# Layer 0's first four tiles normed by halves, rotary tables built on the vector engine, and the conv weights in four mixed pieces

### Which function is being tuned?

```python
shift, scale, gate = split(silu(c) @ w_ada + b_ada, 3)       # w_ada is 1024 x 3072
cshift, cscale, cgate = split(silu(c_ctx) @ w_ada + b_ada, 3)
h  = rms_norm(x,  norm_g) * (1 + scale)  + shift              # 16 tiles of 128 tokens
hc = rms_norm(xc, norm_g) * (1 + cscale) + cshift             # 2 tiles
u  = h @ w_in          # columns: a_val 512, a_gate 512, q 512, k 128, v 128, z 1024
g  = a_val * sigmoid(a_gate)                                  # then a depthwise convolution
q, k = axial_rope(rms_norm(q)), axial_rope(rms_norm(k))       # angle: row*inv for 16 pairs, col*inv for 16 pairs
```

### Which lines change?

1. **Order of the conditioning pieces.** They are loaded and multiplied in the order 2, 0, 3, 1 (scale half 0, shift half 0, scale half 1, shift half 1), into other slots and banks.
2. **Norm by halves.** DVE works on tiles 0 to 3 in four passes of 512 columns: scaled first halves, shifted first halves, scaled second halves, shifted second halves. The transposes use banks 4 and 5 in turn, and DVE makes the last of the four copies into `HT`.
3. **Rotary tables.** SP loads 2 x 128 x 96 float32 right behind tile 0; DVE adds the row part (32 values) to the column part (64 values) in two 2048-wide additions, and sets the context's part. The two large loads are gone.
4. **Conv weights.** Each of the two 512-column loads is two of 256: gate half A, value half A (both on `d_cg`), gate half B, value half B (both on `d_w0`).
5. **Block 0.** Each norm of tiles 4 to 7 stands behind DVE's gated product instead of ahead of it; tiles 6, 7 and 8 move into the k part; the v product and `rstd` and `finish` of k stand ahead of the wait for the q weights; the squares of tiles 8 and 9 move behind v's copy and behind the first q. ACT loads the sigmoid table at the start.

```diff
+    ROPE = AR.alloc([2, 96], F32)
+    SLOT_OF = {2: 3, 0: 0, 3: 2, 1: 1}
+    ADA = [(2, 0, 2), (2, 1, 6), (0, 0, 0), (0, 1, 4), (3, 0, 3), (3, 1, 7), (1, 0, 1), (1, 1, 6)]
+    HBS = [HB0[0], HB0[1], YTf[:, 3072:4096], YTf[:, 13312:14336]]
...
     def sp_x0(sp, t):
         if t in (6, 7):
-            sp.wait_ge(ad_pe, 8)
+            sp.wait_ge(ad_pe, 6)
...
     def sp_setup(sp):
-        for t in range(4):
+        sp_x0(sp, 0)
+        sp.dma_start(out=ROPE, in_=rope_d.rearrange("a p n -> p a n")).then_inc(d_rope, 16)
+        for t in range(1, 4):
             sp_x0(sp, t)
...
     def pool_setup(pool):
-        for i in range(4):
-            pool.dma_start(out=SLOT[i], in_=w_ada_d[0]...[:, :, i * 512:(i + 1) * 512]).then_inc(d_pl[i], 16)
-        wload(pool, W0, d_cg, w_in_d[0], 512, 512, 512)
-        wload(pool, W0, d_w0, w_in_d[0], 0, 512)
+        for i in (2, 0, 3, 1):
+            pool.dma_start(out=SLOT[SLOT_OF[i]], in_=w_ada_d[0]...[:, :, i * 512:(i + 1) * 512]).then_inc(d_pl[SLOT_OF[i]], 16)
+        for half in range(2):
+            wload(pool, W0, [d_cg, d_w0][half], w_in_d[0], 512 + 256 * half, 256, 512 + 256 * half)
+            wload(pool, W0, [d_cg, d_w0][half], w_in_d[0], 256 * half, 256, 256 * half)
...
     def dve_setup(dve):
+        dve.wait_ge(d_rope, 16)
+        for a, tab in ((0, COS), (1, SIN)):
+            dve.memset(tab[:, S:T], 1.0 - a)
+            k = o_dve(dve.tensor_tensor(tab[:, 0:S]..., ROPE[:, a, 0:32]..., ROPE[:, a, 32:96]..., op=ALU.add))
+        dve.wait_ge(ad_s, 2)
+        dve.wait_ge(ad_pe, 1)
+        scale(0, 0, 2)
+        dve.wait_ge(ad_a, 1)
+        for t in range(4):
+            scaled(t, 0)
+        dve.wait_ge(ad_pe, 2)
+        scale(1, 0, 6)
+        dve.tensor_copy(SCRW, ...).then_inc(ad_w, 1)
+        dve.wait_ge(ad_pe, 4)
+        dve.wait_ge(ad_s, 3)
+        for t in range(4):
+            shifted(t, 0)
+        dve.wait_ge(ad_pe, 5)
+        scale(0, 1, 3)
+        dve.wait_ge(ad_a, 3)
+        for t in range(4):
+            scaled(t, 1)
+        dve.wait_ge(ad_s, 5)
+        for t in range(4):
+            shifted(t, 1)
+        dve.wait_ge(nm_tr, 4)
+        dve.tensor_copy(HT[:, :, 384:512], bankb(4).rearrange("p (k q) -> p k q", k=KC)).then_inc(nm_ev, 1)
+        dve.wait_ge(ad_pe, 6)
+        scale(1, 1, 7)
...
     def sp_l0(sp):
-        sp.wait_ge(d_w0, w0_at['conv'])
-        sp.dma_start(out=COS, in_=rope_d[0]).then_inc(d_rope, 16)
-        sp.dma_start(out=SIN, in_=rope_d[1]).then_inc(d_rope, 16)
...
     def pe_l0(pe):
                 if n == 0:
-                    pe.wait_ge(d_cg, 16)
-                    pe.wait_ge(ad_a, 4)
+                    pe.wait_ge(d_cg, 32)
+                if n == 2:
+                    pe.wait_ge(d_w0, w0_at['conv'])
...
-                if i >= 1:
+                if q == 0:
+                    pe_transpose0(pe, 6)
+                    meansq(0)
+                    v_project(0, 0, 512)
+                    pe_transpose0(pe, 7)
+                elif i >= 1 and q >= 2:
                     meansq(q - 1)
...
     def act_l0(act):
                 from_x(5 * b + i)
-                if i >= 1:
+                if b == 0 and i == 0:
+                    act_ht(act, 6, 6)
+                    rstd(0)
+                    values_out(0, 0, 512)
+                    act_ht(act, 7, 7)
+                    act_square0(act, 8)
+                elif b == 0 and i == 1:
+                    act_square0(act, 9)
+                elif i >= 1:
                     rstd(5 * b + i - 1)
...
     def dve_l0(dve):
                 turn(5 * b + i)
-                if i >= 1:
+                if b == 0 and i == 0:
+                    finish(0)
+                    dve_modulate0(dve, 8)
+                elif i >= 1 and (b > 0 or i >= 2):
                     finish(5 * b + i - 1)
```

More of the change, by code:

```diff
@@ L396, in dve_setup @@
         dve.tensor_copy(SCR, SC32[:, 0:16].unsqueeze(2).broadcast_to([128, 16, 128])).then_inc(su_dve, 1)
[L398 to L401, removed]
-        dve.wait_ge(ad_s, 2)
-        scale(0, 0)
-        scale(0, 1)
-        dve.wait_ge(ad_a, 2)
-        for t in range(3):
-            dve_modulate0(dve, t)
@@ L427, in act_setup @@
             act_square0(act, t)
-            if t == 1:
-                shift(0, 0)
-                shift(1, 0)
-        shift(0, 1)
-        shift(1, 1)
-        for t in range(4):
+        shift(0, 0, 0, 3)
+        shift(1, 0, 4, 4)
+        shift(0, 1, 1, 7)
+        for t in range(3):
             act_ht(act, t, t)
-        act_square0(act, 4)
-        act_square0(act, 5)
+        shift(1, 1, 6, 8)
     def pool_row_load(pool, r):
@@ L568, in meansq, with v_project @@
             pe.matmul(bank(6)[:, 0:n], BLKM[:], SQs[m % 2][:, 0:n], start=True, stop=True).then_inc(px_ms, 1)
+        def v_project(b, b0, bn):
+            for j in range(bn // 128):
+                for k in range(KC):
+                    m = pe.matmul(bank(7)[:, j * 128:(j + 1) * 128], HT[:, k, b0 + j * 128:b0 + (j + 1) * 128], WKV[:, k, 128:256],
+                                  start=(k == 0), stop=(k == KC - 1))
+            m.then_inc(pv_pe, 1)
         for b, (b0, bn) in enumerate(BLOCKS):
@@ L583, in pe_l0 @@
                 m.then_inc(cv_ag, 1)
-                if cc >= 1 and 4 * b + 3 + cc < NT:
+                if b > 0 and cc >= 1 and 4 * b + 3 + cc < NT:
                     pe_transpose0(pe, 4 * b + 3 + cc)
-                if n == 0:
-                    pe.wait_ge(d_w0, w0_at['conv'])
+                if n == 3:
+                    pe_transpose0(pe, 4)
                 if n > 1:
@@ L614, in pe_l0 @@
                 pe.wait_ge(pv_act, b)
-            for j in range(bn // 128):
-                for k in range(KC):
-                    m = pe.matmul(bank(7)[:, j * 128:(j + 1) * 128], HT[:, k, b0 + j * 128:b0 + (j + 1) * 128], WKV[:, k, 128:256],
-                                  start=(k == 0), stop=(k == KC - 1))
-            m.then_inc(pv_pe, 1)
+                v_project(b, b0, bn)
             meansq(5 * b + 4)
@@ L711, in dve_l0 @@
                 n = 4 * b + cc
-                if 4 * b + 4 + cc < NT and (b == 0 or cc > 0):
+                if 4 * b + 4 + cc < NT and b > 0 and cc > 0:
                     dve_modulate0(dve, 4 * b + 4 + cc)
```

113 lines of the change are left out of this document (78 added, 35 removed).

### Where does the old version spend its time?

How to read it: one execution, slowest core, us unless ns; L and a number is a source line. 1 busy time by engine, 2 the same in 40 slices (tenths; PEclk the granted TensorE clock), 3 DMA queues, 4 the chain that set the end, 5 groups by cost and what they waited for, 6 DMA issues and landing times.

```text
span 1125.7 us, 20200 instructions; the slowest of 8 cores (1114.5 to 1125.7 us)
## 1 busy us (share of the span) xinstructions
PE 969.4 (86%) x6750; PEld 397.4 (35%) x6820; DVE 652.6 (58%) x993; ACT 688.1 (61%) x903; POOL 111.4 (10%) x167
## 2 busy tenths in 40 slices
PE   4779898788999998999988876989899899988774
PEld 1234444432333332333434443433343333323331
DVE  1458686656244353435887885542315877775767
ACT  1266764599999998998655642312137776764422
POOL 4032010000000000000010122000000100001213
PEclk9989999999999999999989998999899999999987
DMA  9994552582021212431123355222320404044646
GB/s 176 174 257 81 123 95 39 91 157 49 21 50 41 50 39 51 76 114 59 58 92 112 113 137 144 94 29 23 62 29 1 57 1 66 1 94 75 150 107 230
DMA packets 58337, 96.20 MB, mean 85 GB/s; under 512 B 17399, under 2 KB 39383, under 8 KB 57853
## 3 DMA queue, kind: packets, MB, share of 16 engines
q0 software_dynamic: 39376, 38.47, 23.7%
q1 hardware_dynamic: 18862, 56.43, 15.6%
HBM read 100.53 MB, written 16.81 MB: 104 GB/s over the span
## 4 chain that ended last, share of the span: by engine, by line
PE 53%; DVE 14%; issue 11%; ACT 10%; DMA 10%; DVEq 1%; POOL 1%; another core or an unknown queue 0%; ACTq 0%; SPq 0%; POOLq 0%
PE PS L1654 6%; PE PS L785 6%; DMA YT<-w_ada 5%; ACT ARENA L858 5%; PE PS L800 5%; PE PS L1554 3%; PE PS L1021 3%; PE PS L812 3%; PE PS L1631 3%; PE PS L1315 2%; PE PS L608 2%; PE PS L829 2%; PE PS L1666 2%; PE PS L1686 2%; PE PS L1084 2%
## 5 line engine op out<-in xcount | busy, mean ns | idle before, releaser
L858 ACT ACTIVATE ARENA<-PS 128x1024 bf16<-128x1024 f32 x292 | 274.1, 1048 | 10.8 <-PE PS L785 9.3
L1748 ACT ACTIVATE ARENA<-PS 128x1024 bf16<-128x1024 f32 (+1 forms) x112 | 108.2, 993 | 64.8 <-PE PS L1666 64.7
L785 PE MATMUL PS<-ARENA 64*128 64x512 bf16 x576 | 114.0, 388 | 11.8 <-ACT ARENA L858 7.9
L1654 PE MATMUL PS<-HT,W 128*128 128x512 bf16 (+1 forms) x395 | 90.5, 371 | 3.3 <-issue 2.7
L800 PE MATMUL PS<-ARENA 128*64 128x512 bf16 x584 | 92.9, 398 | 0.4 <-ACT ARENA L858 0.4
L1038 PE MATMUL PS<-ARENA,YT 128*128 128x512 bf16 x278 | 70.5, 405 | 9.9 <-DVE ARENA L1214 8.4
L785 PEld LDWEIGHTS PS<-ARENA 64*128 64x128 bf16 x576 | 31.9, 93 | 119.9 <-issue 119.9
L1021 PE MATMUL PS<-HT,W 128*128 128x512 bf16 (+1 forms) x318 | 67.9, 367 | 6.4 <-ACT ARENA L1135 6.3
L895 DVE TENSOR_SCALAR YT<-PS,VT 128x512 bf16<-128x512 f32 (+1 forms) x20 | 13.9, 696 | 99.5 <-PE PS L829 99.5
L1554 PE MATMUL PS<-W,YT 128*128 128x512 bf16 x249 | 61.9, 406 | 9.6 <-DVE YT L1799 4.5
L1686 PE MATMUL PS<-ARENA 128*64 128x512 bf16 (+3 forms) x288 | 49.9, 347 | 15.7 <-DVE ARENA L1810 15.7
(11 more groups left out here) (222 smaller groups left out, 1578.9 us busy)
## 6 DMA issues: line engine op xcount, KB each, us to landing
YT<-w_ada POOLq DMA_DIRECT2D x12, 1024.0 KB, 12.5
XTB<-x SPq DMA_DIRECT2D x16, 512.0 KB, 8.3
xs<-ARENA SPq DMA_DIRECT2D x16, 512.0 KB, 2.9
W<-w_in POOLq DMA_DIRECT2D x6, 1024.0 KB, 30.7
out<-ARENA SPq DMA_DIRECT2D x12, 512.0 KB, 5.9
ARENA<-ARENA SPq DMA_DIRECT2D x64, 82.7 KB, 2.1
ARENA<-x SPq DMA_DIRECT2D x10, 512.0 KB, 6.1
ARENA<-ARENA SPq DMA_DIRECT2D x64, 65.8 KB, 2.0
```

The lines of the kernel that those rows point to most:

```text
L785: m = pe.matmul(to, k, QT[64 * h:64 * (h + 1), p, b * 512:(b + 1) * 512], start=True, stop=True)
L858: act.activation(PTs[n % NPT], PSt[n % 2][:, :].rearrange("p (a n) -> p a n", a=2), AF.Exp, scale=0.125).then_inc(at_e, 1)
L1654: m = pe.matmul(bank(6 + f % 2)[:, 0:tn], Wn[:, k, w0:w0 + 128], HT[:, k, t0:t0 + tn], start=(k == 0), stop=(k == KC - 1))
L1748: act.activation(PT[n % 3][:, :, 0:used], PSt[n % 2][:, :].rearrange("p (h q) -> p h q", h=2)[:, :, 0:used], AF.Exp).then_inc(ne_a, 1)
```

### What were the times without the change?

| | |
|---|---|
| median of 3 runs | 1125.89 us (1124.42 to 1212.48) |
| profiled execution | 1127.67 us, of which the span of its slowest core (core 2) 1125.7 us |
| spans of the 8 cores | 1114.5 to 1125.7 us |
| PE busy | 969.4 us (86%) |
| ACT, DVE busy | 688.1 us (61%), 652.6 us (58%) |
| granted PE clock, slowest core | 0.955 of full speed |
| share of the chain that ended last | PE 53%, DVE 14%, issue 11%, ACT 10%, DMA 10% |

### Did it help?

The edit hardly moved the run time (-0.45%).

| | before | changed |
|---|---|---|
| median of 22 runs each | 1127.95 us (1123.19 to 1212.48) | 1122.90 us (1119.92 to 1173.13) |
| ratio to before | 1 | 0.9955, 95% interval 0.994 to 0.997 |
| profiled execution | 1127.67 us, slowest core 1125.7 | 1123.07 us, slowest core 1121.4 (core 1) |
| PE busy | 969.4 us (86%) | 976.8 us (87%) |
| DMA moved | 96.20 MB | 93.94 MB |

The changed kernel is 5.1 us faster (3.4 to 6.8), 0.5%. The forecast was 4.1 us; the sum came out near the truth, and several steps under it did not.

What follows compares the result with a forecast made beforehand. DMA engines full for the first 84 us, with PE waiting for the q weights, were taken as the bound; 3.4 us earlier weights plus 0.65 us on ACT gave 4.1 us, so median 1121.8 us, range 1114 to 1128.5.

Steps and rivals of the forecast that it cites:

- The landing of the q weights: On the DMA queue: q weights land at 80.8 us instead of 84.2, 3.4 us earlier, with ends at 78.7 and 92.7.
- The tables: On the DMA queue ahead of the q weights: removing the large table loads saves 6.5 us of wall time.
- The small packets: Conv weights on the queue: 4096 packets of 512 B, 69 ns each, instead of 2048 larger ones cost 2.1 us.
- PE up to the q weights: PE from conv to q: small wait for half B, ready for q at 76 to 77, then about 4 us wait.
- the first rival: At q's start: computation sets q's release, q weights landing at or before 77; gain 8 us, 1117.8; chance 0.22.
- The clock: PE's first products after the q-weight wait: less idling could spare up to 1.5 us of slow clock; counted 0.
- Tile 8's norm on DVE: DVE between k and first q: norm ends at 84.8, q's rotation ready about 85; no wait, little to spare.
- the second rival: Queue or DVE: fixed DMA cost shows, or tile 8's norm delays q's turn 2 to 3 us; gain 0 to 1.5; chance 0.15.
- The release by the row: Block 1's second row load releases PE at 118.63 us; everything later hangs on it; expected 4.1 us earlier, at 114.5.
- signs that I gave for being wrong: q starting before 78 or after 83, DVE standing while q waits, row not releasing PE, or offset lost by the end.
- The offset: From block 1's second row to the end: the 4.1 us won at 118 us is found again at the span's end.
- The fixed cost of a DMA: On the queue: about 2.0 us per DMA by the skill's page; two more would take back up to 4.0 us.

Runs made afterwards that it cites:

- e8: Changed kernel with full rotary tables loaded again, tile 8's square and norm behind the first q, tiles from 8 held until q weights landed: 1134.98 us, ratio 1.0047.
- e6: Changed kernel, but DVE begins the norm of the first tiles only after the seventh conditioning product instead of the first: 1124.79 us, ratio 0.9988.
- e10: Changed kernel with only tile 8's load held until the k product: 1126.87 us, ratio 0.9974 to the kernel before.
- e3: Changed kernel with the conv weights in two whole 512-column loads again (part 4 undone): 1122.91 us, ratio 0.9982 to the kernel before.
- e1: Changed kernel with the full rotary tables loaded again behind the conv value weights (part 3 undone): 1128.35 us, ratio 1.003 to the kernel before.
- e11: Changed kernel run once more, unaltered, in a later job: 1121.77 us, ratio 0.9964 to the kernel before.
- e2: Kernel before with part 3 alone, tables built on DVE and the two large loads gone: 1123.04 us, ratio 0.9975.
- e4: Changed kernel with tile 8's square behind ACT's first q copy and its norm behind DVE's first rotation: 1122.49 us, ratio 0.9954 to the kernel before.
- e5: Changed kernel with the loads of tiles 6 and 7 waiting for the first gate product: 1126.27 us, ratio 0.9964 to the kernel before.

### Why was the prediction right or wrong?

**Right.** The conditioning pieces are complete at 41.1 (said: 41 to 42). The conv starts at 51.2 (said: about 51). The tables' additions lie before 20 us and cost nothing. A 512-byte packet takes 1.283 x 9 x 16 / 2733 = 68 ns (said: 65 to 75). Half B lands at 62.3 in the mean (said: 61.4). The norm's last copy takes 0.69 us (bounded by 1.3).

**The landing of the q weights** (said: 80.8, 3.4 us earlier; measured in the mean: 76.3, 8.2 us earlier).
- The tables: 6.5 us said, 8.6 by e8 against e6 and 8.9 by e8 against e10. I priced 7.1 us of all engines and divided by a share of 108%.
- The small packets: 2.1 us said, and about that found, but not by the working that I gave. In 41 to 50 us they carry 1.38 MB in 9 us, 153 GB/s; the large ones 2.87 MB in 19 us, 151 GB/s. Alone, they cost nothing: a packet's duration divided by the window's share was not the wall time, as the share itself rose from 115% to 128%. What is left is their smaller part of an engine beside the 4096-byte packets. e3 has the q weights at 71.5, but on two of its cores one and three tiles landed ahead of them; its other six cores have 70.5, against 72.3 in e10, 1.9 us. The Trainium skill, "DMA: Bandwidth & Descriptors", section "Queues, rings and completion order", has each engine take turns between queues packet by packet; e3 against e10 agrees in sign, and the earlier trace rows showed the same.
- The tiles ahead: I held them constant, at no price. They are not constant. Tiles from 8 on are loaded when earlier ones have been normed; where the weights move forward and the norms less so, fewer get in front: 3.25 before, 2.0 changed, at 1.4 us (e8 against e1) to 2.0 us each (e10 against e11: 4.2 us for 2.1 tiles). That is a feedback which makes the gain larger than its cause, -11.9 us in e2 for tables of 8.6.

With these: -8.6 + 1.9 - 1.25 x (1.4 to 2.0) = -8.5 to -9.2 us, measured -8.2; the small rotary load, 1.0 us at most in the sum, was not measured by itself.

**PE up to the q weights** (said: the wait for half B is small, the wait for q weights stays, 4 us). It is the reverse. On six of eight cores PE waits 4 to 5.3 us for half B and not at all for q; cores 3 and 6 wait 2.6 and 0.8 us for q. I let the first two groups take 9.8 us as before, to 61; they took 7.1, to 58.3, because they now run at full clock (1.89 us for eight, where the earlier trace rows show 3.19 for seven) and a transpose of 0.6 us no longer stands among them. Half B landed where I said, so the error was PE's readiness. Thus the start of q is set by computation behind a wait, the mechanism of the first rival (chance 0.22). Its condition, q weights at or before 77, came true (76.3), its price, a gain of 8 us, did not: q starts at 78.2, and e6 puts the early norm, which I had hidden behind the queue, at 3.7 us of the time.

**The clock** (counted 0, at most 1.5). Before, two stretches ran slow, behind the idle of the norm (59.32) and behind the q weights (84.40, granted clock 0.70). Now the one before q stands behind the wait for half B, and q itself runs at full clock. Stretches of core 1: us, busy time of PE, PEld, DVE, ACT, POOL, granted clock, DMA share, GB/s.

```profile
51.20:58.30 7.10, 7.07 (x32) 3.06 (x32) 1.63 (x3) 3.38 (x6) 0.74 (x2) 1.00 1.07 272
63.42:66.90 3.48, 3.48 (x9) 1.26 (x10) 0.20 (x1) 0.00 (x0) 0.00 (x0) 0.53 1.10 218
78.60:82.20 3.60, 3.60 (x20) 1.56 (x17) 1.73 (x3) 3.60 (x8) 0.30 (x2) 1.00 1.12 169
```

The eight products at 63.42 took 3.48 us at 0.53, near the lower level of 1.2 GHz; the others of q took 1.89 us at the full 2.4. The loss moved with the wait, and one of the two ahead of q's end is gone. But a new one stands behind q, at 90.08 (granted clock 0.67 in the mean up to 95.30), after the 1.99 us in which PE stood for ACT: on five of eight cores the eight products there take 2.6 to 3.5 us, where the kernel before had 1.89 on all. It opened where v's products stood before part 5 moved them forward. PE waits for DVE next (1.64 us at 104.37), so that this cost time is not shown.

**Tile 8's norm on DVE** (said: no wait, some tenths to spare). DVE stood 2.14 us for it, and the first rotation began at 85.36, 3.1 us after ACT had ended its second pass over the first q (81.60 + 0.70). The norm ended at 85.4 (said: 84.8), but q was ready 3 us sooner than I had it. ACT then stood for DVE (rows of ACT: the first q copy, its second pass, two waits and the table load between them):

```profile
81.12 0.60 ACT L691 ACTIVATE ARENA<-PS 128x512 bf16<-128x512 f32 x1
81.60 0.70 ACT L699 ACTIVATE ARENA<-PS,VT 128x512 f32<-128x512 f32 x1
...
91.08 0.69 ACT L708 ACTIVATE ARENA<-PS,EPSC 128x512 f32<-128x512 f32 x1 [0.66 <-DVE ARENA L784]
...
92.51 1.28 ACT L722 ACT_TABLE_LOAD   x1
...
94.80 1.06 ACT L305 ACTIVATE NJUNK<-YT 128x1024 bf16<-128x1024 f32 x1 [0.40 <-DVE ARENA L784]
```

So ACT's stretch from the first q copy (81.12) to the last table load (92.51) is 11.39 us against 11.59 before, 0.2 shorter and not 0.65. This is the tight place of the second rival, late by 3 us, but it did not take the gain. e4 shows that removing the idle time of DVE by this order was not worth it.

**The release by the row.** I read from core 2 that all behind 118.63 hangs on the landing of the second row. On six of eight cores of the kernel before PE did not wait for it, and in the changed kernel on none (in e11 on one), which is one of the signs that I gave for being wrong. The row product moved with the work of PE, DVE and ACT ahead of it.

**The offset.** The row product comes 6.5 us earlier in the mean (said: 4.1): the 6.5 of q's start, with nothing added behind it. Row product -6.5, attention's start -5.6, end of the spans -4.6 us in the first profile; with e11's profile -6.6, -7.4 and -6.4. By the runs of e11's job it is -4.4 ± 1.1. Whether part of the gain is handed back behind block 1 stays open: profiles of single executions on different chips can't tell 2 us.

The fixed cost of a DMA, part of the second rival, would have taken back 4 us. It did not show: the queue carried 153 GB/s in pieces of 0.5 MB (41 to 50 us) where it had carried 151 in pieces of 1 MB (22 to 41 us).

That the forecast of 4.1 us was near was luck: a shift of the queue said too small (by 4.8 us) met a chain behind it that no longer followed the queue, so that q came 6.5 us earlier, and of that not all was found at the end.

### What carries over to other kernels?

A transfer's landing is not its own size after the queue ahead; it depends on what else is released into the queue before it, and that depends on the computation. Taking a large load out gained 2.8 us, starting work early (here with parts 4 and 5 beside it) lost 3.4 us, when done apart, and gained 5.1 together, so measure such parts both alone and left out. When a wait is removed, ask which piece is late next for the engine that waited: here it was half B, then (e5) the q weights again, then (e10, e8) the tiles for ACT. Idle time of one engine (DVE in e4) is no gain if filling it keeps another engine from its work for as long. And where the metric is the slowest of eight cores, the mean of their spans, formed against the old kernel on the same chip, tells 1 us where the metric tells 3.

### What did the runs show of the hardware that I had not expected?

POOL's one-column operations slow down while DVE adds two 2048-wide float32 tables:

```profile
14.60 1.15 POOL L315 TENSOR_SCALAR MSQ<-SS 128x1 f32<-128x1 f32 x1
15.90 2.65 POOL L317 TENSOR_TENSOR RS<-MSQ,NHB 128x1 f32<-128x1 f32 x1
18.63 0.19 POOL L315 TENSOR_SCALAR MSQ<-SS 128x1 f32<-128x1 f32 x1
18.97 0.55 POOL L317 TENSOR_TENSOR RS<-MSQ,NHB 128x1 f32<-128x1 f32 x1
```

1.15 and 2.65 us during the additions (13.48 to 18.1), 0.19 and 0.55 after them; in the kernel before, without the additions, the first pair took 0.19 and 0.57. The Trainium skill, "GPSIMD Engine Reference", section "Specifications", has GpSimd share its SBUF interfaces with VectorE, with contention where a DVE instruction has two SBUF inputs; these additions have two, and the trace agrees. It cost nothing here, as the norm starts at 25.5 us only. The small rotary load took until 13.29, 6 us of DVE's time standing for it, for 98 KB in 256 short rows on engines that were busy for most of that time; it too was covered.
